# The pieces of two attentions in another order, in a two-layer transformer kernel on one core

### What does this kernel compute?

```python
def compress(kv, pos, w1, w2):
    blk = kv[:, cmp_idx] + pos[None, None, :, None, :]
    blk = blk.transpose(0, 1, 3, 2, 4).reshape(B, n_cmp, G, NSA_CMP_LEN * Dh)
    return jax.nn.silu(blk @ w1) @ w2

k_cmp = compress(kc, pos_k, w1_k, w2_k)
v_cmp = compress(vc, pos_v, w1_v, w2_v)
...
p_c = masked_softmax(jnp.einsum('bqghd,bngd->bghqn', qb, k_cmp), valid_c)
o_c = jnp.einsum('bghqn,bngd->bqghd', p_c.astype(v_cmp.dtype), v_cmp)
...
return gb[..., 0, None] * o_c + gb[..., 1, None] * o_s + gb[..., 2, None] * o_w
...
return out @ w_out
```

### Which lines change?

The 48 gate columns are loaded and multiplied ahead of the hidden layer of the compressed keys, and turned inside the next group. The scores of the first job go ahead of the hidden layer of the compressed values; the output layer of the compressed values follows the second scores, in other PSUM banks, and is copied out in two halves. Both hidden layers now use PSUM bank 2. VectorE's subtraction for an earlier job stands between the two maxima instead of behind them. In both attentions the last two jobs' ends move into the output projection: the first output step comes first, then the value product of the last but one job and the transposes of the last, then the second step, then the last value product. The output steps wait for the parts of `xs` that they read, one by one.

```diff
--- before.py
+++ after.py
@@ -347,11 +347,13 @@
 
             for name, values in (("k", "vs"), ("v", "vw")):
                 group(w_in, KV_COLS[values])
+                if name == "k":
+                    unit(w_in[:, :, KV_COLS["gates"]:KV_COLS["gates"] + 48], KC, 48, (lower_ready, 1))
                 w1 = a[f"nsa_cmp_w1_{name}"][0].rearrange("(l p) n -> p l n", p=P)
                 for u in range(2):
                     unit(w1[:, 16 * u:16 * u + 16, :], 16, P, (direct_used, 1))
-                unit(a[f"nsa_cmp_w2_{name}"][0].rearrange("p (k n) -> p k n", k=1), 1, P, (direct_used, 1))
-            unit(w_in[:, :, KV_COLS["gates"]:KV_COLS["gates"] + 48], KC, 48, (lower_ready, 1))
+                unit(a[f"nsa_cmp_w2_{name}"][0].rearrange("p (k n) -> p k n", k=1), 1, P,
+                     (direct_used, 1 if name == "k" else 2))
             group(w_out, 0)
 
             sp.wait_ge(pv_done, len(NSA_JOBS))
@@ -649,27 +651,35 @@
 
                 def f(ahead):
                     act.wait_ge(direct_used, 3 * i + 2)
-                    nc.scalar.activation(csig[:], ps[:, 2 + i, 0:NSA_G * N_CMP], ACT.Sigmoid).then_inc(cmp_sigmoid, 1)
+                    nc.scalar.activation(csig[:], ps[:, 2, 0:NSA_G * N_CMP], ACT.Sigmoid).then_inc(cmp_sigmoid, 1)
                 return f
 
+            def gates_half(ahead):
+                group_summed(ahead)
+                nc.scalar.activation(gsum[:, 0, :], ps[0:48, 4, S:2 * S], ACT.Copy).then_inc(gate_half, 1)
+
+            def gates_sigmoid(ahead):
+                act.wait_ge(gate_turned, 1)
+                nc.scalar.activation(gates[:], ps[:, 5, 0:2 * P].rearrange("p (t n) -> p t n", t=T)[:, :, 0:48],
+                                     ACT.Sigmoid).then_inc(gate_ready, 1)
+
+            def pause(ahead):
+                pass
+
             group([copy_half(1)])
+            split(KC, 48, (0, KC, 0, 48), True)
             direct_units()
-            group([hidden_sigmoid(0)])
+            group([hidden_sigmoid(0), gates_half, pause, gates_sigmoid])
             direct_units()
-            split(KC, 48, (0, KC, 0, 48), True)
             for _ in range(3):
                 none(0)
-            hidden_sigmoid(1)(0)
-            group_summed(0)
-            nc.scalar.activation(gsum[:, 0, :], ps[0:48, 0, S:2 * S], ACT.Copy).then_inc(gate_half, 1)
-            act.wait_ge(gate_turned, 1)
-            nc.scalar.activation(gates[:], ps[:, 1, 0:2 * P].rearrange("p (t n) -> p t n", t=T)[:, :, 0:48],
-                                 ACT.Sigmoid).then_inc(gate_ready, 1)
             act.wait_ge(c_shifted, 1)
             cp = cprob[:].rearrange("p t h n -> p (t h) n")[:, :, 0:N_CMP]
             nc.scalar.activation(cp, cp, ACT.Exp).then_inc(c_exp, 1)
 
             def compressed_turned():
+                link(nc.scalar.activation(norm[:, 1, 2:3], eps[:, 0:1], ACT.Sigmoid))
+                hidden_sigmoid(1)(0)
                 act.wait_ge(c_turned, 1)
                 nc.scalar.activation(cprobT[:].rearrange("p g s -> p (g s)"), ps[:, 1:3, :].rearrange("p b n -> p (b n)"),
                                      ACT.Copy).then_inc(c_prob, 1)
@@ -1123,7 +1133,7 @@
                 def f(ahead):
                     dve.wait_ge(cmp_sigmoid, i + 1)
                     nc.vector.tensor_tensor(hid[:, :, 3 * CPAD:3 * CPAD + N_CMP],
-                                            ps[:, 2 + i, 0:NSA_G * N_CMP].rearrange("p (g n) -> p g n", n=N_CMP),
+                                            ps[:, 2, 0:NSA_G * N_CMP].rearrange("p (g n) -> p g n", n=N_CMP),
                                             csig[:], ALU.mult).then_inc(hid_ready, 1)
                 return f
 
@@ -1133,11 +1143,18 @@
 
             group([heads_out(1, 7), clear(hid[:]), clear(cprob[:]), bias_table_out, blocks(0, 0), blocks(0, 1)],
                   store=0)
+            split(KC, 48, (0, KC, 0, 48), True)
             st["unit"] += 3
-            group([copy_rows(0, vtok[:, 0]), hidden_silu(0), keys_out, blocks(1, 0), blocks(1, 1)])
+            copy_rows(0, vtok[:, 0])(1)
+
+            def gates_sum(ahead):
+                dve.wait_ge(gate_half, 1)
+                done(nc.vector.tensor_tensor(gsum[:, 1, :], ps[0:48, 4, 0:S], gsum[:, 0, :], ALU.add))
+                own_before()
+                nc.vector.tensor_copy(gsum[:, 0, :], gsum[:, 1, :]).then_inc(gate_sum, 1)
+
+            group([hidden_silu(0), gates_sum, keys_out, blocks(1, 0), blocks(1, 1)])
             st["unit"] += 3
-            split(KC, 48, (0, KC, 0, 48), True)
-            copy_rows(1, vtok[:, 1])(1)
 
             dve.wait_ge(c_scores, 1)
             flat = cprob[:].rearrange("p t h n -> p (t h) n")[:, :, 0:N_CMP]
@@ -1149,28 +1166,29 @@
             link(nc.vector.tensor_reduce(cstat[:, 0, :], flat, AX.X, ALU.max))
             nc.vector.tensor_tensor(flat, flat, cstat[:, 0, :].unsqueeze(2).to_broadcast([P, T * NSA_HEADS, N_CMP]),
                                     ALU.subtract).then_inc(c_shifted, 1)
-            hidden_silu(1)(0)
-            dve.wait_ge(gate_half, 1)
-            done(nc.vector.tensor_tensor(gsum[:, 1, :], ps[0:48, 0, 0:S], gsum[:, 0, :], ALU.add))
-            own_before()
-            nc.vector.tensor_copy(gsum[:, 0, :], gsum[:, 1, :]).then_inc(gate_sum, 1)
-            dve.wait_ge(direct_used, 6)
-            nc.vector.tensor_copy(vcmp[:].rearrange("p h n -> p (h n)"),
-                                  ps[:, 3:7, :].rearrange("p b n -> p (b n)")).then_inc(cmp_stored, 1)
-            dve.wait_ge(c_exp, 1)
...
+            copy_rows(0, vtok[:, 1])(0)
+
+            def compressed_probs():
+                dve.wait_ge(c_exp, 1)
+                link(nc.vector.tensor_reduce(cstat[:, 1, :], flat, AX.X, ALU.add))
...
+                                        ALU.mult).then_inc(c_scaled, 1)
+
+            def compressed_values():
+                for i, b in enumerate((0, 6)):
+                    dve.wait_ge(direct_used, 5 + i + 1)
+                    nc.vector.tensor_copy(vcmp[:, 8 * i:8 * i + 8, :].rearrange("p h n -> p (h n)"),
+                                          ps[:, b:b + 2, :].rearrange("p b n -> p (b n)")).then_inc(cmp_stored, 1)
 
             def mix_lower(jobs, n):
 
@@ -1186,13 +1204,15 @@
                 nc.vector.tensor_tensor(xs[:, k:k + w, 1, :], src, xs[:, k:k + w, 0, :],
                                         ALU.subtract).then_inc(mix_ready, 1)
 
-            def attention(jobs, base):
+            def attention(jobs, base, after_bias={}, after_probs={}):
                 for n in range(len(jobs)):
                     kind, i, b = jobs[n]
                     m, par = base + n, (base + n) % 2
                     sb = banks_of(kind)[0]
                     dve.wait_ge(scores, 2 * m + 1)
                     nc.vector.tensor_reduce(stat[:, 0, par, 0:4], ps[:, sb, :].rearrange("p (h k) -> p h k", k=P), AX.X, ALU.max)
+                    if n >= 3:
+                        mix_lower(jobs, n - 3)
                     dve.wait_ge(scores, 2 * m + 2)
                     wide = ps[:, sb + 1:sb + 3, :].rearrange("p b (h k) -> p (b h) k", k=S)
                     link(nc.vector.tensor_reduce(stat[:, 0, par, 4:8], wide, AX.X, ALU.max))
@@ -1204,8 +1224,8 @@
                     scale = {"nsa": DH ** -0.5, "swa": 1.0, "mla": QK ** -0.5}[kind]
                     nc.vector.tensor_scalar(stat[:, 1, par, :], stat[:, 0, par, :], -scale, None,
                                             ALU.mult).then_inc(bias_ready, 1)
-                    if n >= 3:
-                        mix_lower(jobs, n - 3)
+                    if n in after_bias:
+                        after_bias[n]()
                     if 2 <= n < 2 + SLOTS:
 
                         split(4, NW, std_steps(NW)[n % 2], n % 2 == 0)
@@ -1224,10 +1244,12 @@
                         r = stat[:, 3, par, 4 * t:4 * t + 4].unsqueeze(2).to_broadcast([P, 4, w])
                         op = nc.vector.tensor_tensor(v, v, r, ALU.mult)
                     op.then_inc(prob_ready, 1)
+                    if n in after_probs:
+                        after_probs[n]()
                 for n in range(len(jobs) - 3, len(jobs)):
                     mix_lower(jobs, n)
 
-            attention(NSA_JOBS, 0)
+            attention(NSA_JOBS, 0, {0: compressed_probs, 1: compressed_values}, {0: lambda: hidden_silu(1)(0)})
             st_par = lambda: c.n["groups"] % 2
 
             def norm_behind(pending, junk, shift=None, gain_cols=None):
@@ -1594,7 +1616,7 @@
 
                 pe.wait_ge(blk_ready, i + 1)
                 for l in range(CMP_LEN):
-                    op = mm(ps[:, 2 + i, 0:NSA_G * N_CMP], raw_weights(UNITS[i][l // 16], l % 16),
+                    op = mm(ps[:, 2, 0:NSA_G * N_CMP], raw_weights(UNITS[i][l // 16], l % 16),
                             blk[:, l].rearrange("p g n -> p (g n)"), start=(l == 0), stop=(l == CMP_LEN - 1))
                     if l % 16 == 15:
                         op.then_inc(direct_used, 1)
```

(113 more changed lines are left out.)

### What did one profiled run look like?

The page is one execution under the profiler, slowest core; times in us unless marked ns, Lnnn a source line. Parts: engine busy times, 40 slices in busy tenths (PEclk is TensorE's granted clock), DMA queues, the critical chain, the costliest instruction groups (busy, mean ns, idle before and its releaser), DMA issues.

```text
span 2314.0 us, 29480 instructions
## 1 busy us (share of the span) xinstructions
PE 2222.9 (96%) x11498; PEld 1901.3 (82%) x11498; DVE 1508.6 (65%) x1427; ACT 1007.5 (44%) x1254; POOL 15.1 (1%) x40
## 2 busy tenths in 40 slices
PE   7999989999999999999999898999999999999997
PEld 6888878788888888888878697787888888888886
DVE  6676365777778767767778864557555655655655
ACT  5443163454344334334345643535443443443442
POOL 1000000000000000000000000000000000000000
PEclk9999899999999999999999999999999999999999
DMA  8775405877887878878767453154656556656553
GB/s 318 286 280 167 142 24 198 293 236 272 298 284 253 311 254 288 295 255 295 279 241 267 140 193 127 73 200 146 200 184 198 183 191 192 189 192 188 180 199 125
DMA packets 213107, 499.68 MB, mean 216 GB/s; under 512 B 10068, under 2 KB 12680, under 8 KB 199800
## 3 DMA queue, kind: packets, MB, share of 16 engines
q1 hardware_dynamic: 211528, 491.16, 62.0%
q0 software_dynamic: 1456, 6.72, 0.8%
HBM read 495.68 MB, written 2.17 MB: 215 GB/s over the span
## 4 chain that ended last, share of the span: by engine, by line
PE 58%; issue 36%; DVE 3%; ACT 2%; DMA 1%; SPq 0%; POOL 0%; DVEq 0%; ACTq 0%; POOLq 0%
PE ps L1497 17%; PE ps L1486 9%; PE ps L1488 9%; PE ps L1487 9%; PE ps L1502 9%; PE ps L1666 2%; ACT prob L688 1%; PE ps L1544 1%; PE ps L1672 1%; DMA raw<-in_nsa_w_in_dram 1%; PE ps L1720 1%; PE ps L1611 0%; DVE stat L1198 0%; PE ps L1597 0%; PE ps L1561 0%
## 5 line engine op out<-in xcount | busy, mean ns | idle before, releaser
L893 DVE TENSOR_TENSOR lower<-raw,upper 128x1024 fp32r<-128x1024 f32 (+1 forms) x733 | 883.9, 1216 | 531.8 <-ACT upper L494 528.6
L494 ACT ACTIVATE upper<-raw 128x1024 fp32r<-128x1024 f32 (+1 forms) x733 | 769.5, 1055 | 962.2 <-PE ps L1488 529.5
L1497 PE MATMUL ps<-xs,upper 128*128 128x512 f32 x2688 | 677.9, 394 | 6.5 <-issue 4.0
L1497 PEld LDWEIGHTS ps<-xs,upper 128*128 128x128 f32 x2688 | 485.7, 190 | 96.2 <-issue 6.8
L1486 PE MATMUL ps<-upper,hidden 128*128 128x512 f32 x1024 | 399.2, 390 | 0.2 <-DVE lower L893 0.2
L1487 PE MATMUL ps<-lower,hidden 128*128 128x512 f32 x1024 | 398.5, 389 | 0.0
L1488 PE MATMUL ps<-upper,hidden 128*128 128x512 f32 x1024 | 398.4, 389 | 0.0
L1502 PEld LDWEIGHTS ps<-xs,lower 128*128 128x128 f32 x2688 | 367.5, 191 | 26.3
L1502 PE MATMUL ps<-xs,lower 128*128 128x256 f32 x2688 | 375.6, 283 | 0.0
L1486 PEld LDWEIGHTS ps<-upper,hidden 128*128 128x128 f32 x1024 | 192.3, 188 | 40.9 <-DVE lower L893 1.4
L1488 PEld LDWEIGHTS ps<-upper,hidden 128*128 128x128 f32 x1024 | 192.2, 188 | 40.2
(11 more groups left out here) (255 smaller groups left out, 1178.7 us busy)
## 6 DMA issues: line engine op xcount, KB each, us to landing
raw<-in_ffn_w_dram SPq DMA_DIRECT2D x128, 1024.0 KB, 6.0
raw<-in_w_ff_dram SPq DMA_DIRECT2D x128, 1024.0 KB, 5.3
modraw<-in_w_mod_dram SPq DMA_DIRECT2D x96, 1024.0 KB, 7.9
raw<-in_nsa_w_in_dram SPq DMA_DIRECT2D x40, 1024.0 KB, 5.2
raw<-in_nsa_w_out_dram SPq DMA_DIRECT2D x16, 1024.0 KB, 7.4
raw<-in_ple_w_gate_dram SPq DMA_DIRECT2D x16, 1024.0 KB, 5.2
raw<-in_w_out_dram SPq DMA_DIRECT2D x16, 1024.0 KB, 5.1
raw<-in_w_in_dram SPq DMA_DIRECT2D x12, 1024.0 KB, 5.3
```

Of the source, the lines that this page charges most:

```text
L494: nc.scalar.activation(dst, src, ACT.Copy).then_inc(upper_ready, 1)
L893: nc.vector.tensor_tensor(low, src, up, ALU.subtract).then_inc(lower_ready, 1)
L1497: mm(ps[:, 4 * par + f, :], up[:, kk, f * P:(f + 1) * P], both, start=(k == 0), stop=False, skip_group_check=True)
```

### How fast was the old version?

| | before |
|---|---|
| time, median of 3 runs | 2311.46 us (2309.69 to 2314.82) |
| the profiled execution: time, span | 2315.86 us, 2314.0 us |
| TensorE (PE) busy | 2222.9 us, 96% |
| VectorE (DVE) busy | 1508.6 us, 65% |
| ScalarE (ACT) busy | 1007.5 us, 44% |
| mean granted TensorE clock | 0.985 |
| DMA | 499.68 MB, 216 GB/s over the span |

### Faster or slower?

The edit saved 0.82% of the run time.

| | before | changed |
|---|---|---|
| median | 2313.14 us (2309.69 to 2316.66, 4 runs) | 2296.51 us (2295.01 to 2297.76, 4 runs) |
| the profiled execution: time, span | 2315.86 us, 2314.0 us | 2295.83 us, 2294.1 us |
| TensorE busy | 2222.9 us, 96% | 2214.2 us, 97% |
| mean granted TensorE clock | 0.985 | 0.989 |

The four runs before are the three of the first table and one more. The ratio is 0.9918, with a 95% interval from 0.9904 to 0.9932, which is 15.7 to 22.2 us of the median before; the medians are 16.6 us apart. TensorE does the same products (11498 instructions in both) and is busy 8.7 us less: the same products ran at a higher mean clock. The rest of the 19.9 us between the two spans is idle time.

The account below looks back on a forecast made before the run. The prediction took TensorE, busy 96% of the span, to bound the kernel. Gains of 17.1 us less a 2.5 us price left 14.6 us, giving 2297 us, 8 times in 10 between 2290 and 2304 us.

Parts of the forecast that it names:

- no wait for the copied compressed values ahead of the first scores: First attention: TensorE's wait ahead of the first scores goes, as the copy moves behind the second scores; 2.1 us.
- the second hidden layer covers the wait ahead of the second scores: First attention: 7.25 us of moved work covers 3.1 us of the 3.5 us wait for the first exponentials.
- no half clock behind that wait: First attention: the eight second score products and the rest of that job win 2 us of slow clock.
- VectorE's earlier subtraction shortens two waits: First attention: two waits for the mixed output's lower half, 3.3 us together, lose some 2 us.
- the first output step covers the last transposes' wait, first attention: End of first attention: the step fills 2.2 of 3.3 us, itself waiting for the last exponentials.
- no half clock behind it: Ends of both attentions: slow clock behind the last transposes' wait goes, 1.5 us in each.
- the same in the late attention: End of late attention: the same kind of hole, 4.2 us, of which 2.7 us counted as won.
- price: third scores wait: First attention: 2.5 us set against the gain, for ScalarE's sigmoid between exponentials and VectorE's copies inside the second job.
- The feared way to a slower kernel: Values' group weights held up by gates' load or ScalarE's wait; about 20 us, ending at 2317 us; slower overall 0.04.

### Why was the prediction right, and where its terms were off?

The main cause is that TensorE, which is busy 96% of the span, had holes in the two attentions in which it waited for ScalarE and VectorE, and that independent products now stand in them: its waits in the first attention fell from 14.9 to 5.8 us, those at the end of the late one from 4.2 to 3.2 us, and three stretches of half clock behind the filled holes, worth 1.7 us each, are gone. The changed kernel took 2296.5 us against 2313.1 us; the forecast was 2297 us. With the old ends of the attentions put back it took 2305.5 us, and the kernel before with the new ends alone 2309.7 us, where the kernel before took 2315.4 us beside them: 9.8 us for the front and 5.7 us for the ends, 15.5 us together, against 16.6 us for the whole.

Term by term, in us of TensorE's time, from the two traces and the runs that undid one part:

| step | forecast | measured |
|---|---|---|
| no wait for the copied compressed values ahead of the first scores | 2.1 | 2.1 |
| the second hidden layer covers the wait ahead of the second scores | 3.1 | 3.1 |
| no half clock behind that wait | 2 | 1.7 |
| VectorE's earlier subtraction shortens two waits | 2 | 2.3 |
| the first output step covers the last transposes' wait, first attention | 2.2 | 1.7 |
| no half clock behind it | 1.5 | 1.7 |
| the same in the late attention | 2.7 | 1.0 |
| no half clock behind it | 1.5 | 1.7 |
| price: third scores wait | -2.5 | -1.3 |
| not in the sum: the first compressed keys no longer wait for VectorE | 0 | 1.1 |
| sum | 14.6 | 15.1 |

- The hidden layer was the clearest case. With it alone moved back ahead of the first scores, the wait of 3.06 us returned, the clock was at half for 3.4 us behind it, and the first attention took 138.67 us instead of 133.85 us: 3.06 and half of 3.4 are the 4.8 us. The Trainium skill ("TensorE: Matmul & The Clock Gate", section "Terms") puts the price of a slow clock at the slow time times one less the granted ratio; at a ratio of one half that is what these numbers show.
- The gain of 2 us from VectorE's subtraction for an earlier job, moved between its two maxima, was sized right: with the subtraction alone put back behind them, in one execution, the two waits of TensorE for it, ahead of value products, went from 0.65 and 0.29 us to 1.62 and 1.63 us and the stretch around them took 2.3 us longer.
- The late attention's end was sized too large, 2.7 us for 1.0 us. The step that failed is the one that lets the first output step fill most of the hole of 4.2 us. That step writes banks that the last exponentials are read from, so it waited 2.13 us itself; and the last value product, now closer to the one before it, waited another 1.05 us for VectorE to read the banks that it writes. 4.17 less 2.13 less 1.05 are 1.0 us. In the first attention the step waited 1.01 us and the last but one value product 0.58 us, and 1.7 us were left of 3.33 us. The forecast had named the step's wait for the last exponentials and counted 2.2 and 2.7 us in spite of it; the other wait was not in it.
- The 1.5 us of slow clock behind each of the two end holes rested on rows that show the waits alone. The clock's own record gives 3.4 us at half clock behind each, so 1.7 us.
- The price, a wait of the third scores, was sized too large, 2.5 us for 1.3 us. It is one table load of ScalarE, 1.28 us, for the exponential behind the moved sigmoid, and the third scores wait 1.29 us. The copies of the compressed values by VectorE, counted with it, cost TensorE nothing that a row shows.
- A wait of 1.1 us, ahead of the compressed keys' output layer, was left out of the sum. It is gone in the changed trace; VectorE now takes the group's rows out ahead of that layer's sigmoid. This term, like the 2.1 us of the copied values, was not undone by itself; it is read from the traces.
- These errors cancel to 0.5 us, and the forecast was counted from 2311.5 us where the four runs before had a median of 2313.1 us: the gain was 16.6 us and not 14.6 us. That 2297 us came within 0.5 us of the measured time is thus partly luck; that the holes were worth what they were counted for, within some 2 us, is not.
- The feared way to a slower kernel, weights held up by the gates' narrow load or by ScalarE's wait for the turned gates, did not show: in the changed trace TensorE has no wait for a split or a load between 224 and 360 us.

The spans of the two profiled executions differ by 19.9 us, more than the table's sum. 1.7 us of it lie outside the two attentions, and 3.4 us are the clock's in another place: under the 64 narrow score products of the compressed keys it was at half for 13.7 us before and 6.9 us in the changed kernel. With the new ends alone, where the same instructions stand up to there in the same order as before, it was also 6.9 us; with these products one step earlier in the changed kernel it was 6.9 us again, and in two other runs with the changed kernel's order up to there 10.2 us. So this part cannot be credited to the change from one pair of traces.

### What carries over to other kernels?

Where one engine bounds a kernel, list its waits in the stretch that a change touches, and for each ask which independent work could stand in it, and what that work itself must wait for: a filler that writes the banks the hole is waiting on fills only the part behind their last reader. Count the half clock behind a wait of some microseconds with the wait: here it added 1.7 us to each wait of 3.1 to 4.2 us that was filled, about half as much again, while behind the late attention's wait of 2.2 us it came in only three of the seven traces. When differences are of a few microseconds, compare stretches between the same instructions in two traces, and set the clock's part of each apart, before one total is laid against another.

### What was not expected of the hardware?

TensorE's clock fell to half, that is from 2.4 to 1.2 GHz, not only behind idle time. Under the 64 score products of 15 columns each it fell in all seven traces while the engine was shown busy without a gap (11.2 of 11.2 us before, 8.3 of 8.3 us in the changed kernel; the ends of products are modelled), and it rose again only 3 to 5.5 us after the wide products had resumed. How long it stayed at half differed between executions of the same instructions: 13.7 us in the kernel before and 6.9 us in the one with the new ends alone; 6.9 us in the changed kernel and 10.2 us in the one with the old ends put back, which has the changed kernel's instructions up to there. In the late attention, which is the same in both, the run with the compressed scores a step earlier had 13.7 us at half clock and took 75.48 us, the changed kernel 6.8 us and 72.23 us. What sets the length, and why the clock falls there at all, was not tested.
